# Branch projections that begin with the second half of the tokens, three of their gates kept in SBUF

**Profile.** The page is one execution under the profiler, slowest core; times in us unless marked ns, Lnnn a source line. Parts: engine busy times, 40 slices in busy tenths (PEclk is TensorE's granted clock), DMA queues, the critical chain, the costliest instruction groups (busy, mean ns, idle before and its releaser), DMA issues.

```text
span 2478.2 us, 38450 instructions; the slowest of 8 cores (2468.4 to 2478.2 us)
## 1 busy us (share of the span) xinstructions
PE 2420.7 (98%) x12804; PEld 1208.6 (49%) x12804; DVE 1672.3 (67%) x2720; ACT 500.0 (20%) x777; POOL 341.6 (14%) x313
## 2 busy tenths in 40 slices
PE   5999999999999999999999999999998999999998
PEld 4899644444444444444444444444443444444443
DVE  2688766666676876867768764444457888884866
ACT  1122233333312122121121222222220000000211
POOL 2111121212100000000000000000002223221432
PEclk9999999999999999999999999999999999999999
DMA  9744645444546465656452234455489589659562
GB/s 160 144 107 104 136 107 136 127 113 117 118 69 120 90 114 96 102 94 116 85 107 53 58 87 143 125 148 136 121 276 281 172 272 301 224 184 320 194 228 96
DMA packets 89038, 358.03 MB, mean 144 GB/s; under 512 B 7440, under 2 KB 40336, under 8 KB 59536
## 3 DMA queue, kind: packets, MB, share of 16 engines
q0 software_dynamic: 19920, 151.01, 32.2%
q1 hardware_dynamic: 59936, 195.64, 23.9%
q10 hardware_dynamic: 8992, 8.92, 1.0%
HBM read 363.94 MB, written 125.83 MB: 198 GB/s over the span
## 4 chain that ended last, share of the span: by engine, by line
PE 91%; DMA 6%; DVE 1%; issue 1%; POOL 0%; DVEq 0%; SPq 0%; ACT 0%; ACTq 0%; POOLq 0%
PE ps L295 74%; PE ps L422 9%; PE ps L312 7%; DMA mx_s<-arena 2%; DMA arena<-y_s 1%; DMA arena<-xT 1%; DMA arena<-wo_s 1%; PE ps L333 1%; PE ps L326 0%; DVE arena L566 0%; DVE arena L681 0%; DVE arena L642 0%; DVE arena L616 0%; DVE ps L607 0%; POOL arena L1020 0%
## 5 line engine op out<-in xcount | busy, mean ns | idle before, releaser
L295 PE MATMUL ps<-arena 128*128 128x512 bf16 x8960 | 1942.8, 380 | 17.8 <-DVE arena L642 10.0
L295 PEld LDWEIGHTS ps<-arena 128*128 128x128 bf16 x8960 | 875.9, 98 | 1076.3 <-issue 28.7
L566 DVE TENSOR_TENSOR arena<-arena 128x1024 bf16<-128x1024 bf16 x480 | 333.8, 739 | 16.5 <-DMA arena<-wo_s 16.3
L312 PE MATMUL ps<-arena 128*128 128x256 bf16 x2048 | 231.7, 276 | 25.8 <-DMA arena<-xT 24.8
L312 PEld LDWEIGHTS ps<-arena 128*128 128x128 bf16 x2048 | 202.2, 99 | 52.2 <-issue 26.8
L422 PE MATMUL ps<-arena 128*128 128x512 bf16 x1024 | 221.2, 379 | 0.0
L432 ACT ACTIVATE arena<-ps 128x512 f32<-128x512 f32 x160 | 95.5, 597 | 598.8 <-PE ps L295 586.2
L578 DVE TENSOR_TENSOR arena<-ps,arena 128x512 f32<-128x512 f32 x160 | 109.8, 686 | 126.1 <-PE ps L295 126.0
L946 POOL DMA_DIRECT2D arena<-w_q x64 | 34.8, 544 | 1146.8 <-PE ps L295 1099.7
L583 DVE TENSOR_TENSOR arena<-arena,ps 128x512 f32<-128x512 f32 x160 | 110.0, 687 | 98.4 <-PE ps L295 87.3
L588 DVE TENSOR_TENSOR ps<-arena,ps 128x512 f32<-128x512 f32 x160 | 111.3, 696 | 84.7 <-PE ps L295 78.0
(11 more groups left out here) (63 smaller groups left out, 1015.2 us busy)
## 6 DMA issues: line engine op xcount, KB each, us to landing
arena<-w_q POOLq DMA_DIRECT2D x64, 1024.0 KB, 11.3
g_s<-arena SPq DMA_DIRECT2D x32, 1024.0 KB, 6.6
arena<-g_s SPq DMA_DIRECT2D x64, 512.0 KB, 11.0
arena<-wo_s POOLq DMA_DIRECT2D x32, 1024.0 KB, 10.3
y_s<-arena SPq DMA_DIRECT2D x32, 768.0 KB, 6.1
arena<-y_s SPq DMA_DIRECT2D x24, 1024.0 KB, 15.6
mx_s<-arena SPq DMA_DIRECT2D x64, 256.0 KB, 4.3
arena<-mx_s SPq DMA_DIRECT2D x16, 1024.0 KB, 7.4
```

The costliest lines, as they stand in the source:

```text
L295: m = e.matmul(out, lhs[:, k], rhs[:, k], start=(k == 0 and not more), stop=(k == 7), skip_group_check=more)
L312: m = e.matmul(ps[:, n % 4, 0:256], xk[:, c // 2, k // 2, (c % 2) * 128:(c % 2 + 1) * 128], wv[:, k, :], start=(k == 0), stop=(k == KC - 1))
L566: e.tensor_tensor(out=SUMF[sums_of(w)][:, k], in0=plainf(w, ai, aj), in1=plainf(w, bi, bj), op=op).then_inc(s_ws, 1)
```

**Starting point.**

- time, median of 3: 2481.96 us (2479.34 to 2679.41)
- time of the profiled execution: 2479.79 us
- span of the slowest core: 2478.2 us (cores: 2468.4 to 2478.2)
- TensorE busy: 2420.7 us, 98%
- VectorE busy: 1672.3 us, 67%
- ScalarE, GpSimd busy: 500.0 us, 20%; 341.6 us, 14%
- DMA: 358.03 MB, mean 144 GB/s

**Computes.**

```python
p = x @ W_in                      # [uA | vA | zA | xB | cB | bB | zB | gA | gB]
ya = chunked_sgu(ua, va, ...) * silu(za)
yb = bb * causal_conv3(cb * xb) * silu(zb)
gate_a = sigmoid(ga + b_gate[:D]); gate_b = sigmoid(gb + b_gate[D:])
merged = gate_a * (ya @ W_oa) + gate_b * (yb @ W_ob)
out = merged @ W_out
x = layer_norm(2 ** 0.25 * x + out)
```

**Change tried.** The token half of a projection is now `o_half(u)`: half 1 first, then half 0. The output blocks go in the order 7, 6, 0, 1, 2, 3, 4, 5 (`EO`). The weight slabs are laid out in the new order on the host, and the rows of x and of the output are rotated by 8 chunks of 128 tokens to follow. The last three gate slabs are reordered (`GATES`), so that quads 125, 126 and 127 make three of the four gates that the first projections need. These three (`KEPT`) are neither stored nor loaded: the gate of quad 125 is written by ScalarE straight into OG[0][0], and those of 126 and 127 into the GT buffers, which are OG[1][0] and OG[1][1]. The vector engine's multiply waits for ScalarE there instead of for a load. The loads of y keep their order among each other, but between them there are no longer the waits for the gates of quads 125, 126 and 127, their stores, and the gate loads. `mg_d` is read in the new order of halves. Cut from the diff below: the same renaming in `store_mg`, one output store of ScalarE and a second load of `mg_d`; empty lines are left out.

```diff
@@ -32,7 +32,21 @@
 def q_z(h, tp): return 4 * h + 2 * tp + 1
 def q_b(j, m, tp): return 32 + 8 * j + 2 * m + tp
 def q_g(s, tp): return 96 + 2 * s + tp if s < 13 else 122 + 3 * tp + s - 13
-def q_o(tp, pr, b, r): return 128 + 16 * tp + 4 * pr + 2 * b + r
+GATES = list(range(13)) + [14, 15, 13]
+EO = [7, 6, 0, 1, 2, 3, 4, 5]
+def o_half(u): return 1 - u // 4
+def o_block(u, r): return EO[2 * (u % 4) + r]
+KEPT = {(0, 0): 125, (1, 0): 126, (1, 1): 127}
...
@@ -204,6 +218,8 @@
     def ve_of(g): return STAT[:, 96 + (g % 2) * 16:104 + (g % 2) * 16]
     def last_blocks(): return [XY[(NCH - 1) % NXY][:, n * 512:(n + 1) * 512] for n in range(4)]
+    def rows(c): return slice((c + 8) % NCH * 128, (c + 8) % NCH * 128 + 128)
     def d_base(c): return 192 + (c % 6) * 48
...
@@ -506,15 +521,19 @@
                     e.wait_ge(s_y, 4 * n + k - 1)
                     e.activation(out=SZ[k % 2], in_=bank(q, k), func=AF.Silu).then_inc(s_con, 1)
         for q in range(96, 128):
-            s = SLAB_OF[q] - w_g(0)
+            s = GATES[SLAB_OF[q] - w_g(0)]
             i = q - 96
+            gate = OG[0][0] if q == KEPT[0, 0] else GT[i % 2]
             second(q)
             for k, (c, t) in enumerate(TILES):
                 tile_done(q, k)
                 if k == 0:
                     e.wait_ge(s_y, 128)
-                    e.wait_ge(s_gs[i % 2], 16 * (i // 2))
-                e.activation(out=GT[i % 2][:, 2 * c + t, :], in_=bank(q, k), func=AF.Sigmoid,
+                    if q == KEPT[0, 0]:
+                        e.wait_ge(s_ys, 16 * 32)
+                    else:
+                        e.wait_ge(s_gs[i % 2], 16 * (14 if i == 31 else i // 2))
+                e.activation(out=gate[:, 2 * c + t, :], in_=bank(q, k), func=AF.Sigmoid,
                              bias=pp_bgate((s % 2) * 16 + (s // 2) * 2 + c)).then_inc(s_con, 1)
         for q in range(128, NQ):
             second(q)
...
@@ -877,7 +896,12 @@
                 elif k == 3:
                     c11(q)
                 e.wait_ge(s_st, 6 * q + 3 + k)
-                e.wait_ge(s_og[b][r][k // 2], 16 * (u + 1))
+                if (b, r) not in KEPT:
+                    e.wait_ge(s_og[b][r][k // 2], 16 * (u + 1))
+                elif u > 0:
+                    e.wait_ge(s_og[b][r][k // 2], 16 * u)
+                else:
+                    e.wait_ge(s_con, 4 * KEPT[b, r] + k + 1)
                 og = OG[b][r][:, 2 * c + t, :]
                 e.tensor_tensor(out=og, in0=og, in1=bank(q, k), op=ALU.mult).then_inc(s_con, 1)
...
@@ -1058,26 +1082,26 @@
             e.dma_start(out=y_d[br * 2 + tp][:, :, i, :], in_=YS[:, 0:6, :]).then_inc(s_ys, 16)
-        def gate_at(w, ee, tp): return q_g(2 * ee + w, tp) - 96
+        def gate_at(w, ee, tp): return q_g(GATES.index(2 * ee + w), tp) - 96
         Y_ORDER = ((0, 1), (3, 2), (1, 6), (5, 4), (4, 5), (6, 7))
-        def load_y(br, tp, q, at):
+        def load_y(br, half, q, at):
             b, used = Y_ORDER[at]
+            tp = 1 - half
             e.wait_ge(s_ys, 16 * (16 * br + 14 + tp + 1))
             e.wait_ge(s_q, 7 * q + used)
             e.dma_start(out=XR[br][b], in_=y_d[br * 2 + tp][:, b if b < 2 else b - 1]).then_inc(s_yb[br][b], 16)
         def load_og(b, r, k, u):
-            tp, pr = divmod(u, 4)
-            i = gate_at(b, 2 * pr + r, tp)
+            i = gate_at(b, o_block(u, r), o_half(u))
             e.wait_ge(s_gs[i % 2], 16 * (i // 2 + 1))
             c = 1 - k
             e.dma_start(out=OG[b][r][:, 2 * c:2 * c + 2], in_=g_d[i][:, 2 * c:2 * c + 2]).then_inc(s_og[b][r][k], 16)
         def load_xy(c):
-            e.dma_start(out=XY[c % NXY], in_=xtok_d[c * 128:(c + 1) * 128, :]).then_inc(s_xy[c % NXY], 16)
+            e.dma_start(out=XY[c % NXY], in_=xtok_d[rows(c), :]).then_inc(s_xy[c % NXY], 16)
         for g in range(15):
             store_mx(g)
...
@@ -1089,32 +1113,23 @@
             store_y(n)
         for n in range(16, 32):
             store_y(n)
-        for q in range(96, 128):
+        for q in range(96, 125):
             i = q - 96
             e.wait_ge(s_con, 4 * q + 4)
             e.dma_start(out=g_d[i], in_=GT[i % 2]).then_inc(s_gs[i % 2], 16)
-            if q == 112:
-                e.wait_ge(s_ys, 16 * 32)
-                for k in range(2):
-                    load_og(0, 0, k, 0)
-            if 123 <= q < 127:
-                for at in ((0, 1), (2, 3), (4,), (5,))[q - 123]:
-                    load_y(0, 0, 124, at)
-            if q == 126:
-                for at in range(4):
-                    load_y(1, 0, 127, at)
+            if q == 123:
+                load_y(0, 0, 124, 0)
+                load_y(0, 0, 124, 1)
+        for at in range(2, 6):
+            load_y(0, 0, 124, at)
+        for at in range(4):
+            load_y(1, 0, 127, at)
         e.wait_ge(s_q, 7 * 128)
         for k in range(2):
             load_og(0, 1, k, 0)
-        e.wait_ge(s_gs[0], 16 * 16)
-        for k in range(2):
-            load_og(1, 0, k, 0)
         load_y(1, 0, 127, 4)
         load_y(1, 0, 127, 5)
-        e.wait_ge(s_gs[1], 16 * 16)
-        for k in range(2):
-            load_og(1, 1, k, 0)
         for u in range(8):
             if u == 3:
                 for at in range(6):
...
@@ -1124,7 +1139,7 @@
                 load_xy(0)
                 for r in range(2):
                     e.wait_ge(s_ms[r][0], 16 * 4)
-                e.dma_start(out=MGS[0], in_=mg_d[0]).then_inc(s_ml[0], 16)
+                e.dma_start(out=MGS[0], in_=mg_d[2]).then_inc(s_ml[0], 16)
                 e.wait_ge(s_q, 7 * 159)
                 load_xy(1)
                 load_xy(2)
...
@@ -1159,17 +1174,17 @@
         e.dma_start(out=LNB, in_=bass.AP(lnb_t, 0, [[0, 128], [1, D]])).then_inc(s_ln, 16)
         for c in range(NCH - 1):
             e.wait_ge(s_lb, c + 1)
-            e.dma_start(out=out_d[c * 128:(c + 1) * 128, :], in_=XY[c % NXY]).then_inc(s_out[c % NXY], 16)
+            e.dma_start(out=out_d[rows(c), :], in_=XY[c % NXY]).then_inc(s_out[c % NXY], 16)
             if c + NXY < NCH:
                 e.wait_ge(s_out[c % NXY], 16 * (c // NXY + 1))
                 load_xy(c + NXY)
             if c in (1, 6):
                 tb = 2 + c // 4
                 e.wait_ge(s_d, 16 * (tb - 1))
-                e.dma_start(out=MGS[tb % 2], in_=mg_d[tb]).then_inc(s_ml[tb % 2], 16)
+                e.dma_start(out=MGS[tb % 2], in_=mg_d[tb - 2]).then_inc(s_ml[tb % 2], 16)
         for n in (0, 2):
             e.wait_ge(s_lz, n + 1)
-            e.dma_start(out=out_d[(NCH - 1) * 128:, n * 512:(n + 1) * 512], in_=last_blocks()[n]).then_inc(s_out[(NCH - 1) % NXY], 16)
+            e.dma_start(out=out_d[rows(NCH - 1), n * 512:(n + 1) * 512], in_=last_blocks()[n]).then_inc(s_out[(NCH - 1) % NXY], 16)
         for i in range(NXY):
             e.wait_ge(s_out[i], 16 * (len(range(i, NCH, NXY)) + (3 if i == (NCH - 1) % NXY else 0)))
...
@@ -1221,10 +1236,10 @@
     parts = [quad_slabs(w_in0[:, m * D:(m + 1) * D]) for m in range(9)]
     w_q = [parts[m][h] for h in range(8) for m in (0, 2)]
     w_q += [parts[3 + m][j] for j in range(8) for m in range(4)]
-    w_q += [parts[7 + s % 2][s // 2] for s in range(16)]
+    w_q += [parts[7 + s % 2][s // 2] for s in GATES]
     w_q = f(np.stack(w_q))
     oa, ob = quad_slabs(f(w_oa[0])), quad_slabs(f(w_ob[0]))
-    w_o = f(np.stack([(oa, ob)[b][2 * pr + r] for pr in range(4) for b in range(2) for r in range(2)]))
+    w_o = f(np.stack([(oa, ob)[b][o_block(u, r)] for u in range(4) for b in range(2) for r in range(2)]))
     w_out0 = f(f(w_out[0]).reshape(16, 128, 4, 512).transpose(2, 1, 0, 3)).reshape(4, 128, 8192)
     wsT = f(np.transpose(np.asarray(w_s[0], np.float32), (2, 0, 1)).reshape(128, 8 * 128))
     bs = f(b_s[0])
```

More of the change, by code:

```diff
@@ L437, in store_mg @@
         def store_mg(u, r, t):
-            tp, pr = divmod(u, 4)
-            ee = 2 * pr + r
+            tp, ee = o_half(u), o_block(u, r)
             e.wait_ge(s_mg, 4 * (2 * u + r) + (3 if t else 4))
@@ L1150, in run_sp @@
             e.wait_ge(s_ms[r][1], 16 * 4)
-        e.dma_start(out=MGS[1], in_=mg_d[1]).then_inc(s_ml[1], 16)
+        e.dma_start(out=MGS[1], in_=mg_d[3]).then_inc(s_ml[1], 16)
         e.wait_ge(s_st, 6 * NQ)
```

**Effect.** Run time stayed within half a per cent, down by 0.33%.

| | before | after |
|---|---|---|
| time, median of 7 | 2481.78 us | 2472.36 us (2470.56 to 2475.47) |
| ratio | 1 | 0.9967 (95% interval 0.9957 to 0.9978) |
| time of the profiled execution | 2479.79 us | 2470.56 us |
| spans of the cores | 2468.4 to 2478.2 us | 2456.2 to 2469.0 us |
| TensorE busy | 2420.7 us | 2418.8 us |

The kernel became 0.33% faster, which is 8.2 us by the ratio (0.0033 x 2481.78; 5.5 to 10.7 by its interval) and 9.4 us by the medians. TensorE's work is the same; its idle time became less. Some executions, of the kernel before and of the experiments, ran with a lower clock on one half of the cores; the ratios leave them out, and one experiment had too few others for a ratio.

A forecast was written before the change was run, and what follows sets the result against it. TensorE, busy for 98% of the span, was taken to bound the kernel, so only idle time could be regained: 7.4 + 1.0 + 1.7 = 10 us, giving 2472 us, range 2465 to 2480.

The forecast's parts named there:

- a late gate: Start of the branch projections: vector engine idle 7.66 us until a gate lands, so TensorE waits 7.4 us for its sum.
- the stores ahead of the load: Queue before the projections: three 1 MB gate stores go, the last directly ahead of the load that came late.
- 3 MB less is queued ahead: Ahead of the late gate load: an estimated 3 / 0.304 = 10 us, more than the 7.66 us it was late.
- the last store's place ahead of the load: Before the projections: the store of the last gate stood directly ahead of the late load; no size of its own.
- The sum: Start of the branch projections: 7.4 us sum wait, 1.0 us y block wait and 1.7 us clock, 10 us gained.
- the clock: After the stall: weight loads 0.43 us apart for eight matmuls, granted clock 0.91; another 1.7 us (8 x 0.21) gained.
- The mis-sized term: Start of the branch projections: TensorE's 7.4 us wait for the vector engine's sum of two y blocks, counted as gained.
- the 1.0 us wait for a y block: Start of the branch projections: TensorE's wait for a y block from DRAM should go too, 1.0 us.
- the later stages: After the start of the branch projections: they keep their waits and sizes.
- The rivals: Projections: y loads crowd out weight slabs, some 3 us more wait, 2485 us; or half the stall stays, 2477 us.

**Why the prediction was right.**

The main cause is the three gate stores of 1 MB that were issued just before the projections began. They were ahead of one gate load that is made in both kernels, in the one queue of SyncE, and they made everything issued behind them land later. With them the load's first half landed 23.5 to 26.2 us after its issue, where 17.7 us would have been in time; without them it lands after 12.4 to 14.0 us. TensorE's wait behind it fell from 5.7 to 9.3 us to 0.7 us. With the stores put back the time was that of the kernel before (ratio 1.0001, 0.9991 to 1.0012); with SyncE's waits for the gates put back and no stores it stayed at 0.9963 (0.9948 to 0.9978). With the stores left out of the kernel before, the gain was there (ratio 0.9959, 0.9935 to 0.9983).

- The prediction said that TensorE's idle time at the start of the branch projections comes from a late gate: the vector engine waits for it, so its sum of two y blocks is late, so TensorE waits. This held. Before, the vector engine waited 7.66 us for the gate and TensorE 7.36 us for the sum; after, the first wait is gone and the second is 0.66 us.
- It said that the stores ahead of the load were the reason. This held: two gate loads put back behind it left the time at 0.9954 of the kernel before, and SyncE's waits for the gates put back alone left it at 0.9963. It had one thing wrong about the loads: it said that the three removed ones stood among the y loads and that the last y blocks were asked for before them. In the kernel before one was issued long before the y loads, one ahead of the last two and one behind them. Since loads behind the late one turned out to cost nothing, this didn't matter for its wait.
- It gave the order of halves and blocks no term in the sum. The order is no part of the gain: with the new order and all gates through DRAM the kernel took 2488.32 us, 0.2% (by medians) to 0.4% (by the ratio) more than before. The order has a price, since a gate that could be loaded early is now made last; keeping the gates takes the price away.
- It estimated that 3 MB less is queued ahead and that the load comes 10 us earlier, from 3 MB at 304 GB/s. On the slowest cores it came 25.2 - 13.5 = 11.7 us earlier, and what had not landed when it was issued went from 5 MB to 2 MB. But these 3 MB are one store and two y loads, not three stores: the first two stores had landed 16.3 and 4.1 us before the load was issued. They acted through the y loads behind them: with SyncE's waits alone put back the last y load landed 12.0 to 17.9 us after its issue, with the stores too 18.5 to 25.5 us. The store directly ahead, put back alone, made the load's landing only 1.8 us longer in the mean of the cores, and the waits alone 1.4 us. The prediction named the last store's place ahead of the load as if it were telling; by itself that store causes no stall. How the two earlier stores share the rest was not measured.
- The sum was 7.4 + 1.0 + 1.7 = 10 us. Quad 130, read from the time between ScalarE's copies in that quad and the next, shows 22.23 - 12.91 = 9.3 us: 7.36 - 0.66 = 6.7 us from the wait for the sum, 1.0 us from the wait for a y block, and 1.6 us from the clock (22.23 - 12.08 - 7.36 - 0.99 = 1.8 us lost to it before, and 12.91 - 12.08 - 0.66 = 0.2 us after). The mis-sized term is the first, which was counted as if it went to zero. 0.7 us stays on every core of the kernel after. There the vector engine begins the sum at 1870.77 us, directly behind its last multiply of the quad before, so no transfer holds it any more.
- It took the 1.0 us wait for a y block as a gain, and the later stages as unchanged. That wait went, and with it 1.0 us in this quad, but only three of the eight cores had had it (0.5 to 1.0 us). It came back neither with the stores put back nor with two gate loads put back. The slowest core of the kernel after waits 1.1 us for y blocks at another place instead, some 230 us later; why was not looked for. Its other waits from 1900 to 2300 us fell from 5.2 to 3.4 us.
- It was 2472 us that was predicted and 2472.36 us that was measured, of which some is luck: the medians differ by 9.4 us, and the ratio gives 8.2 us with an interval of 5.5 to 10.7.
- The rivals did not come. On no core did TensorE wait for a weight slab of the projections, although y loads went out earlier, and of the stall 0.7 of 7.4 us stayed, not half.

The Trainium skill, page "DMA: Bandwidth & Descriptors", section "Queues, rings and completion order", says that each DMA engine consumes the descriptors of one hardware queue in ring order, and that SyncE's transfers share one such queue. The runs agree: 1 MB of loads issued right behind the gate load left its landing at 12.1 to 15.0 us beside 12.4 to 14.0 us, and three stores issued ahead of it, with their waits, brought it to 22.9 to 27.7 us.

**What to carry to other kernels.**

When a load is late in a crowded stretch, look at what its queue was given before it, stores too: the transfer that ought to go may be one that nobody waits for. It may even have landed before the late load was issued, as two of the three stores here had, and still have pushed back what stands between. Compute the moment at which the load would have been in time (here 17.7 us after its issue), since only what a landing is late by can be gained, with the clock that the stall costs: here the load came 11.7 us earlier and 6.7 us of the wait for it went. Data that is made last and used first can stay on the chip, and reordering the work so that this is so should be judged together with it, for the order alone made this kernel 0.2 to 0.4% slower.

**What the runs showed of the hardware.**

- With stores in the mix the DMA engines were busier for the same bytes. From 1846 to 1883 us the kernel before moved 304 GB/s at a busy share of 0.99, and the same kernel without the three stores moved 304 GB/s at 0.87; the kernel after with the stores put back moved 285 GB/s at 0.89. The cause wasn't looked for; the stretches also hold different transfers.
- A store of 1 MB landed quickly or slowly by what was there before it: with the three stores put back, two of them landed after 8.7 us and the last, behind five y loads issued in the 12 us before it, after 24.0 us, as this row of their line shows. With that last store put back alone it landed after 13.4 us.

```profile
DMA to landing us min/median/max: 8.7/8.7/24.0
```

- After 7.36 us of idle time TensorE's next weight loads came 0.43 us apart for eight matmuls, the pace of 1.2 GHz, and that cost 1.8 us with what the restart cost besides. After 0.66 us of idle time the pace did not change. The Trainium skill, page "TensorE: Matmul & The Clock Gate", section "Wait — 56ns, not 53.3ns?", gives 426.7 ns from start to start for 512 columns at 1.2 GHz and 215.7 ns at 2.4 GHz; the 0.43 us of the trace agree with the first.
